# A dilated attention stage: the keys of a residue laid side by side by Pool

### What does this kernel compute?

```python
DILATION_PATTERNS = ((128, 1), (512, 4), (2048, 16))

def dilated_band_attention(q, k, v, rel_bias, window, dil):
    span = window // dil                       # 128 in all three
    ...
    qb = to_blocks(q)                          # (n_blk, 128, dil, heads, 64)
    kc = with_prev(to_blocks(k))               # each block with the one before
    vc = with_prev(to_blocks(v))
    ...
    s = jnp.einsum('bnqrhd,bnkrhd->bnrhqk', qb, kc) * head_dim ** -0.5 + bias
    s = jnp.where(mask, s, NEG_INF)
    m = jnp.max(s, axis=-1, keepdims=True)
    p = jnp.exp(s - m)
    l = jnp.sum(p, axis=-1)
    o = jnp.einsum('bnrhqk,bnkrhd->bnqrhd', p, vc) / ...
    lse = m + jnp.log(l)
```

### What was edited?

Pool copies each turned block of keys, after VectorE has put it into `kT_all`, into two further arrays, one for dilation 4 and one for 16, in which the keys of a residue are neighbours. It deals block u + 1 before it sends off the output of unit u. The scores of the second and third pattern stream from these arrays; the queries are read as before. TensorE waits once, before the first scores of the second pattern, for all 16 deals. To make room, the output buffers `osb` are laid over the record buffers of the stage before (`R["rec"]`, 1280 float32 per partition each).

```diff
--- before.py
+++ after.py
@@ -975,7 +975,7 @@
     sp.dma_start(g["v"][u % 4][:, :], step_tokens(S["qkvu"], u, 2 * AW, 3 * AW)).then_inc(g["v_in"][u % 4], 16)
 
 
-def stage_attention(nc, g, A, S):
+def stage_attention(nc, g, A, S, R):
 
 
 
@@ -984,10 +984,11 @@
     with Ctx(nc) as c:
         qk, vv, qk_in, v_in = g["qk"], g["v"], g["qk_in"], g["v_in"]
         qT, kT = c.sb("qT_all", [P, NP_, T]), c.sb("kT_all", [P, NP_, T])
+        kD, kd_d = {d: c.sb(f"kT_dealt{d}", [P, NP_, T]) for d in DILS[1:]}, c.sem("kT_dealt_done")
         pr = [c.sb(f"probs{b}", [P, 2, 2 * P]) for b in range(4)]
         pT = [c.sb(f"probsT{b}", [P, 2, 2, P]) for b in range(2)]
         nm = [c.sb(f"negmax{b}", [P, 2]) for b in range(4)]
-        osb = [c.sb(f"osb{b}", [P, AW + 2 * NH]) for b in range(4)]
+        osb = [R["rec"][b][:, 0:AW + 2 * NH] for b in range(4)]
         tick = c.sb("tick", [P, 4])
         ps_t = c.ps("ps_qk", [P, NP_, P])
         ps_s = [c.ps(f"ps_s{b}", [P, 2 * P]) for b in range(4)]
@@ -1038,9 +1039,8 @@
             back = P if has_prev(u) else 0
             if DILS[p] == 1:
                 return kT[lo:hi, j, P * u - back:P * u + P]
-            if DILS[p] == 4:
-                return kT[lo:hi, j, :].rearrange("c (q s) -> c s q", s=4)[:, i, P * r - back:P * r + P]
-            return kT[lo:hi, j, :].rearrange("c (q s) -> c s q", s=16)[:, 4 * i + r, :]
+            at = P * (4 * i + r)
+            return kD[DILS[p]][lo:hi, j, at - back:at + P]
 
         with nc.Block() as block:
             @block.sync
@@ -1055,7 +1055,19 @@
 
             @block.gpsimd
             def _(pool):
+                def deal(u):
+                    pool.wait_ge(t_ev, turned(f"k{u}"))
+                    for d in DILS[1:]:
+                        n = P // d
+                        for j in range(NP_):
+                            mm = nc.gpsimd.tensor_copy(kD[d][:, j, :].rearrange("c (s q) -> c q s", s=d)[:, n * u:n * u + n, :],
+                                                       kT[:, j, P * u:P * u + P].rearrange("c (q s) -> c q s", s=d))
+                    mm.then_inc(kd_d, 1)
+
+                deal(0)
                 for u in range(NU):
+                    if u + 1 < NT:
+                        deal(u + 1)
                     pool.wait_ge(o_ev, u + 1)
                     pool.dma_start(step_tokens(S["o"][u // NT], u, 0, AW + 2 * NH), osb[u % 4][:, :]).then_inc(o_st[u % 4], 16)
                 for b in range(4):
@@ -1076,6 +1088,8 @@
                     u, j = m // NP_, m % NP_
                     if u <= NT and j == 0:
                         pe.wait_ge(t_ev, turned(f"k{min(u, NT - 1)}"))
+                    if m == NP_ * NT:
+                        pe.wait_ge(kd_d, NT)
                     if m > 1:
                         pe.wait_ge(s_sb, m - 1)
                     for h in range(2):
@@ -2597,7 +2611,7 @@
         with Ctx(nc) as ca:
             ga = {**g, "bias": ca.sb("bias", [P, len(DILS), NH, 2 * P]), "bias_in": ca.sem("bias_in"), **attention_buffers(ca)}
             stage_ssm(nc, ga, A, S, R)
-            stage_attention(nc, ga, A, S)
+            stage_attention(nc, ga, A, S, R)
         cr.__exit__(None, None, None)
         stage_branches(nc, g, A, S)
         stage_mix(nc, g, A, S)
```

### What did one profiled run look like?

The page is one execution under the profiler, slowest core; times in us unless marked ns, Lnnn a source line. Parts: engine busy times, 40 slices in busy tenths (PEclk is TensorE's granted clock), DMA queues, the critical chain, the costliest instruction groups (busy, mean ns, idle before and its releaser), DMA issues. The chain is left out here.

```text
span 3282.6 us, 42701 instructions
## 1 busy us (share of the span) xinstructions
PE 2825.6 (86%) x13746; PEld 2251.6 (69%) x13747; DVE 1747.5 (53%) x3553; ACT 1196.8 (36%) x2095; POOL 332.2 (10%) x412
## 2 busy tenths in 40 slices
PE   5789999899988799996998999598899999888850
PEld 2367788787867677774787887477677777776640
DVE  6753633525114454454775544656655456557648
ACT  0231011211111466675221332346555545455632
POOL 5501110111101000000000000100000000000012
PEclk9889999999999899997999999599999999999885
DMA  7762423322238531124454432558664647568868
GB/s 228 275 216 91 154 77 112 130 73 84 77 103 266 174 106 58 60 79 168 150 190 168 152 138 109 192 207 289 225 245 153 217 179 266 211 236 319 312 229 325
DMA packets 254206, 578.11 MB, mean 176 GB/s; under 512 B 39492, under 2 KB 90708, under 8 KB 247805
## 3 DMA queue, kind: packets, MB, share of 16 engines
q1 hardware_dynamic: 223100, 478.52, 42.0%
q0 software_dynamic: 19168, 65.43, 5.2%
q10 hardware_dynamic: 11808, 32.51, 2.5%
HBM read 442.79 MB, written 148.81 MB: 180 GB/s over the span
## 5 line engine op out<-in xcount | busy, mean ns | idle before, releaser
L872 PE MATMUL pso<-w_in_hi,h_hi 128*128 128x512 f32 x1024 | 410.3, 401 | 24.1 <-issue 12.2
L872 PE MATMUL pso<-w_in_lo,h_hi 128*128 128x512 f32 x1024 | 405.3, 396 | 0.0
L872 PE MATMUL pso<-w_in_hi,h_lo 128*128 128x512 f32 x1024 | 402.7, 393 | 0.0
L1983 DVE TENSOR_TENSOR w_lo<-w_lo,w_hi (+1 forms) x132 | 293.3, 2284 | 0.0
L1977 ACT ACTIVATE w_hi<-w_lo (+1 forms) x132 | 241.4, 1902 | 82.2 <-DMA w_lo<-in_w_dram 82.0
L872 PEld LDWEIGHTS pso<-w_in_hi,h_hi 128*128 128x128 f32 x1024 | 195.3, 191 | 67.0 <-issue 21.2
L2444 DVE TENSOR_TENSOR w_lo<-w_raw,w_hi 128x2048 fp32r<-128x2048 f32 x100 | 224.4, 2286 | 24.3 <-ACT w_hi L2402 24.3
L2358 PE MATMUL ps_g<-w_hi,xgT_hi 128*128 x400 | 179.4, 448 | 64.5 <-DVE w_lo L1983 53.3
L872 PEld LDWEIGHTS pso<-w_in_lo,h_hi 128*128 128x128 f32 x1024 | 194.5, 190 | 44.3
L872 PEld LDWEIGHTS pso<-w_in_hi,h_lo 128*128 128x128 f32 x1024 | 195.2, 191 | 42.3
L1178 ACT ACTIVATE probs<-probs,negmax 128x256 f32<-128x256 f32 (+1 forms) x384 | 173.4, 453 | 97.9 <-DVE negmax L1149 95.6
(11 more groups left out here) (504 smaller groups left out, 5427.3 us busy)
## 6 DMA issues: line engine op xcount, KB each, us to landing
w_lo<-in_w_dram SPq DMA_DIRECT2D x64, 2048.0 KB, 14.7
w_raw<-in_w_dram SPq DMA_DIRECT2D x32, 2048.0 KB, 9.1
s_yb<-yo ACTq DMA_DIRECT2D x50, 512.0 KB, 4.7
wmod<-in_w_mod_dram SPq DMA_DIRECT2D x48, 512.0 KB, 5.6
rec<-s_rec SPq DMA_DIRECT2D x32, 640.0 KB, 5.8
xt<-in_x_dram SPq DMA_DIRECT2D x32, 512.0 KB, 5.4
rec<-in_w_in_dram SPq DMA_DIRECT2D x32, 512.0 KB, 5.1
s_qkvu<-proj_st SPq DMA_DIRECT2D x16, 1024.0 KB, 4.8
```

The source lines that it names most:

```text
L872: mm = nc.tensor.matmul(pso[n][:, :], a[b][:, k, :], w[:, k, cols], start=k == 0 and m == 0, stop=k == KD - 1 and m == 2)
L1983: v.tensor_tensor(w13_piece(E["lo13"], side, j), w13_piece(E["lo13"], side, j).bitcast(F32), w13_piece(E["hi13"], side, j), ALU.subtract). ...
```

### How fast was the old version?

| | us |
|---|---|
| median of 3 runs | 3286.43 (3282.16 to 3289.72) |
| the profiled execution's own time | 3284.33 |
| its span | 3282.6 |
| scores of the three patterns, first and last start | 1097.5 to 1501.5 |
| TensorE busy, 1262 to 1380 us (second pattern) | 118.00 of 118, granted clock 1.00 |
| TensorE busy, 1385 to 1500 us (mostly the third) | 113.23 of 115, granted clock 1.00 |
| VectorE, ScalarE, Pool busy, 1385 to 1500 us | 59.71, 81.99, 9.19 |

### What was expected?

TensorE was taken as the bound where the change acts. Savings of 28, 3 and about 7 us were summed to about 37 us, less 2 us for VectorE, giving 3251 us, range 3242 to 3265 us.

### Faster or slower?

The kernel needs nearly the same time, 0.45% less.

With the change the kernel takes 3267.03 us, the median of 10 runs (3263.05 to 3305.64), against 3284.25 us before (10 runs, 3282.09 to 3289.72). The ratio is 0.9955, with a 95% interval of 0.9933 to 0.9977. That is faster by 17 us, or 0.45%: small, but clear of the noise. 35 us was forecast, and the time lies outside the stated range of 3242 to 3265 us. Nine of the ten runs lie between 3263 and 3280 us. What follows compares both with the trace before.

What follows compares the result with a forecast made beforehand.

Steps and rivals of the forecast that it cites:

- the wide pairs of the second pattern: Second pattern's 48 pairs with 256-wide scores: each falls from 1.28 us to the first pattern's 0.70, 28 us in all.
- the third pattern: 64 narrow pairs there: ScalarE comes next, so at most 0.14 us a pair; about 7 us with each unit's end step.
- the disturbance of VectorE: Pool's added copies disturb VectorE; 2 us were taken off the gain for it.
- the narrow pairs: 128-wide scores, second and third patterns: strided weight load stays, stream falls to about 0.6 us; 3 us for the second's 16.
- ScalarE's 1.34 us a pair: Third pattern: ScalarE busy 1.34 us from first exponential to end of turned copy, leaving at most 0.14 us a pair.
- Pool's copies: 128 copies of 128x128 on idle Pool: under 0.4 us each, some 3 us per unit of 9.5 us.
- the last deal: Before the second pattern: 8.7 us lie between the last deal's keys and the first scores that read them.
- The rival in which they cost 1.5 us each: First pattern: strided writes make Pool's copies 192 us against 143, holding VectorE; about 3300 us, chance of slower 0.03.

Runs made afterwards that it cites:

- the second comparison: The changed kernel run once more, unaltered, for a second trace, against the kernel before: 3269.72 us (4 runs) against 3285.42 us, ratio 0.9952.

### Why was the prediction wrong?

It had the direction and the mechanism right: the strided stream of the keys cost TensorE time, TensorE set the pace, and the later stages start by as much earlier. The sizes of three terms were wrong: the wide pairs of the second pattern, the third pattern, and the disturbance of VectorE. All three count against the gain.

**The main cause: the queries' strided weight load kept part of the gain.** This is the step that failed. A pair's scores are 256 wide (a wide pair) where the unit has a block before it, 128 wide (a narrow pair) where not. The prediction took a wide pair's scores in the second pattern to fall from 1.28 us to the 0.70 us of the first pattern. It named the strided weight load, but charged it to the narrow pairs alone. The trace after has 0.84 us, with pairs 2.20 us apart instead of 2.06: 48 x 0.14 = 6.7 us less than forecast. For the narrow pairs 0.2 us each was forecast and 0.09 us came (0.83 to 0.74 in the second pattern, 0.79 to 0.71 in the third). Forecast for the later patterns was 38 us from the terms as written (28, 3 and 7); measured was 23.9 us (251.2 to 227.3). When the queries too were read as neighbours, with the change otherwise whole (3245.24 us, one run), four weight loads fell from 0.55 to 0.30 us, a wide pair's scores to 0.70 us, a narrow one's to 0.49, and the two patterns to 215.0 us. That is 36.2 us less than before the change. So 12.3 us hung on the stride that the change left in place. They are not simply the missing 14 us. In the second pattern 31 us was forecast, 20.9 came (151.1 to 130.2 us), and 26.4 with the queries' stride gone too. That is half of what was missing there; with that stride gone, one pair of four in a wide unit still came 2.34 us behind the one before, not 2.06, with TensorE waiting for ScalarE's exponential.

In the third pattern 7 us was forecast, with ScalarE's 1.34 us a pair as the next limit, and 2.9 us came (100.1 to 97.2); a unit of four pairs fell from 6.23 to 6.05 us. Two of its four pairs went from 1.49 to 1.40 us, held by the weight load: with the queries near they come every 1.18 us, so 1.34 us was no floor. The other two stayed at 1.49 and 1.77 us in all three kernels. They follow the copy of a unit's output: VectorE waits for the last values, and TensorE then for VectorE's negation and ScalarE's exponential. Three pairs of each unit at 0.14 us would have made the 7 us; two gained, by 0.09 us each.

The Trainium skill (SBUF — State Buffer, Door 1: The DMA port swizzle) says that a run of reads keeps full bandwidth only while it meets the same 16-byte line again, and puts the stride that is free at 4 elements of fp32. The trace agrees with the first half. It differs from the second: with the queries' stride alike, a wide pair's scores took 1.28 us with the keys at a step of 4 elements and 0.84 us with neighbours, so the measurement decides.

**The second cause: Pool's copies shut out one VectorE instruction.** Two microseconds were taken off for a disturbance of VectorE. The trace shows 4.1 us in the first pattern (152.8 to 156.9), and the deals alone, with the scores' old stride, lengthened the stage by 4.0 us and the kernel by a ratio of 1.0023 (1.0013 to 1.0033). The instruction is the negation of the two maxima, a [128, 2] operation from SBUF to SBUF. It lasted up to 1.83 us instead of 0.17, at the longest to the end of Pool's eight copies. Split into two instructions of one column, none took over 0.16 us, and the fourteen units after the first came back to 139.4 us from 141.6. The first unit came back in part, from 14.3 to 13.3 us, where it had been 12.4. The last 1 us goes with the clock, which rose 8 or 9 us after the first scores against 6. With no copy of Pool in the first units the clock rose 8 us after them too, and the first unit took 13.4 us. So about 3 of the 4.1 us are the hold and about 1 us is the clock's later rise, which no run ties to the deals.

The Trainium skill (SBUF — State Buffer, Who interferes with whom) states that VectorE in its two-port mode (both of its SBUF port pairs on one tensor) and Pool hold one shared port pair in turn, whoever comes first, for a whole instruction, and that an instruction with at most one SBUF input outside that mode doesn't meet Pool at all. In what is held the trace agrees: the SBUF-to-SBUF negation was, and the fused add and maximum, with one input in PSUM, was not (at most 0.43 us beside the same copies once the negation was split). In how long it differs: up to eight and sixteen copies, not one.

**What came as forecast.** Pool's copies were cheap (2.2 us for eight) and no wait of TensorE for the last deal appeared. The rival in which they cost 1.5 us each did not come about.

**The sum.** In the stage, 23.8 us from the new streams alone and 4.0 us back from the deals alone give 19.8 us, and the whole change shows 19.8 us. The kernels' times add up less well: 28.6 us less and 8.2 us more give 20.3 us, and the whole change measured 15.7 us beside them. The measured gain is 17 us (ratio 0.9955, 0.9933 to 0.9977) in the first comparison. What lies outside the stage varied between 2872 and 2883 us over the traces (span less stage) without order, which is more than that difference.

**What stays open.** One of ten runs of the change took 3305.64 us (none of four in the second comparison went over 3271.84), and its trace shows TensorE at the lower clock for 106 us after the first scores. A run with the split negation took 3295.56 us, with a mean granted clock of 0.904 against 0.921 to 0.926 in the others, so the negation's hold is not a needed condition for it. No run of the kernel before went over 3292.20 us, in 19 runs of one comparison and 13 of another. What started the long stretch in just those executions isn't shown. That a gap made by the deals can lower the clock is shown: with the deals begun after the fourth unit and made two blocks at a time TensorE ran dry for 2.66 us, its clock fell to 0.50, and the kernel took 3302.19 us.

### What carries over to other kernels?

A matmul has two SBUF operands. Before crediting a relaid one with the duration of a row where both lie side by side, read the weight loads of that row: if they are shorter (0.30 against 0.55 us for four here), the other operand's stride stays as a floor. Then look for pairs that another wait paces already, such as those behind a unit's output copy here: they gain nothing. Work that is moved to an idle Pool isn't free for VectorE: look for small SBUF-to-SBUF instructions between two engines' waits, and keep Pool's runs of copies short. Eight copies at a time cost about 3 us over the stage; sixteen at a time, begun later, made the kernel slower than it had been.

### What did the runs show of the hardware that was not expected?

The hold could last to the end of Pool's whole run of back-to-back copies, not of one: up to 1.83 us behind eight, 3.83 us and more behind each of four runs of sixteen, where one copy takes 0.41 us. Behind eight it didn't always: of 16 negations in one trace six waited for the last copy, and ten got through 0.26 to 1.31 us earlier. What decides isn't shown. A VectorE instruction of two elements per partition could thus stop TensorE for 2.66 us.

A granted clock of 0.50 held for 106 us, though TensorE was busy 97% to 100% of every 10 us from 1100 to 1199 us. The Trainium skill (TensorE: Matmul & The Clock Gate, What's actually happening) says that the lower state is the default and that activity releases it. By that rule this stretch should have been short; this trace differs, and the measurement decides.
